# Gate and up slabs of a two-layer decoder trunk as one Strassen step each

## The edit

Of each FFN the first pair of slabs stays as it was. Each of the other 20 slabs now brings, for one block of 128 hidden features, both the gate and the up columns: a 2 x 2 of weight blocks (half of the model dimension x gate or up) against a 2 x 2 of token blocks (half of the model dimension x 256 tokens). It is multiplied in Winograd's form of Strassen's step. `sums_13`, `sum_2` and `sum_4` form four sums of weight blocks on VectorE per slab; `plain_blocks` and `plain_low` split the three plain blocks that are used, `sums_13`/`low_13` and `sums_24`/`low_24` split the sums. `token_sums` forms four sums of token blocks once per FFN from unrounded tokens (`xr`, copied by ScalarE from the turned tiles at three of the four FFNs). TensorE makes seven products (`seven`), each 4 x 3 matmuls of 256 tokens; two of them accumulate onto an earlier product's bank. VectorE then adds the products to the four output blocks (`us`, `cs`), partly from ScalarE's copies `p1c` and `p5c`. The hidden activation is kept in full (`hp`), and its split into `hh` and `hl` is made during the last such slab and the down slabs. Weight buffers are three instead of two; the sums always use the same one, and the plain blocks alternate between the other two. A slab is loaded by four DMAs with rows of 128 columns instead of two with rows of 256. The diff, cut:

```diff
@@ -94,15 +94,32 @@
         xh = place("xh", [P, KD, SEQ], F32R)
         xl = place("xl", [P, KD, SEQ], F32R)
         raw = [place(f"raw{i}", [P, 2048]) for i in range(2)]
-        wh = [place(f"wh{i}", [P, 2048], F32R) for i in range(2)]
-        wl = [place(f"wl{i}", [P, 2048], F32R) for i in range(2)]
+        wh_at = top[0]
+        wh = [place(f"wh{i}", [P, 2048], F32R) for i in range(3)]
+        wl = [place(f"wl{i}", [P, 2048], F32R) for i in range(3)]
         big_at = top[0]
-        hh = place("hh", [P, KF, SEQ], F32R)
         hl = place("hl", [P, KF, SEQ], F32R)
+        top[0] += int(44.25 * KB1)
 
         def big(name, kb, shape, dt=F32):
             return at(name, shape, dt, big_at + int(kb * KB1))
 
+
+        hp = big("hp", 0, [P, KF, SEQ])
+
+        def hh_at(c):
+
+            return 84.25 + 2 * (c - 4) if c in (4, 5) else 60 + 2 * c if c < 4 else 68.25 + 2 * (c - 6) if c < 14 else 44 + 2 * (c - 14)
+
+        hh = [big(f"hh{c}", hh_at(c), [P, SEQ], F32R) for c in range(KF)]
+        sums_hi = [big(f"sum_hi{i}", kb, [P, 4, 256], F32R) for i, kb in enumerate((44, 52, 68.25, 76.25))]
+        sums_lo = [big(f"sum_lo{i}", kb + 4, [P, 4, 256], F32R) for i, kb in enumerate((44, 52, 68.25, 76.25))]
+        sums_x = [big(f"sum_x{i}", 20 + 4 * i, [P, 4, 256]) for i in range(4)]
+        xr = [big(f"xr{i}", 68.25 + 8 * i, [P, KD, 256]) for i in range(2)]
+        tw = big("tw", 60, [P, 4, 512])
+        p1c = big("p1c", 84.25, [P, 256])
+        p5c = big("p5c", 85.25, [P, 256])
+        us = big("us", 86.25, [P, 2, 256])
 
         q = big("q", 0, [P, 4, SEQ])
         kT = big("kT", 8, [P, SEQ])
...
@@ -176,7 +192,7 @@
         lnw = tmp("lnw", 0, [P, D])
         lnb = tmp("lnb", 4, [P, D])
         sil = [tmp(f"sil{i}", 2 * i, [P, SEQ]) for i in range(2)]
-        hp = [tmp(f"hp{i}", 4 + 2 * i, [P, SEQ]) for i in range(2)]
+        cs = tmp("cs", 4, [P, 3, 256])
 
         positions_in = tmp("positions_in", 8, [P, SEQ], I32)
         turns = tmp("turns", 8, [P, SEQ])
...
@@ -373,8 +405,42 @@
                 return 4, 512
             return 8, 256
 
+        def in_sums(g):
+
+            n = g % S_LAYER
+            if n >= S_FFN + S_MIX:
+                n -= S_FFN + S_MIX
+            return 2 <= n < KF
+
         def loads_of(g):
-            return {S_FFN: 3, S_FFN + 1: 3, S_FFN + 2: 2, S_FFN + 3: 2}.get(g % S_LAYER, 1)
+            return 2 if in_sums(g) else {S_FFN: 3, S_FFN + 1: 3, S_FFN + 2: 2, S_FFN + 3: 2}.get(g % S_LAYER, 1)
+
...
@@ -451,6 +517,15 @@
             def gate_up(g, gu, layer, j, i):
                 load(g, tiles(gu, layer)[:, :, i * 256 + j * DFF:i * 256 + j * DFF + 256])
 
+            def gate_and_up(g, gu, layer, c):
+
+                slot = g % 2
+                sp.wait_ge(w_lo.sem, 2 * g - 2)
+                w = tiles(gu, layer)
+                for i, (half_, j) in enumerate(((0, 1), (0, 0), (1, 1), (1, 0))):
+                    sp.dma_start(raw[slot][:, 512 * i:512 * i + 512].rearrange("p (k c) -> p k c", c=P),
+                                 w[:, 4 * half_:4 * half_ + 4, c * P + j * DFF:c * P + j * DFF + P]).then_inc(raw_in[slot][half_].sem, 16)
+
             def rows(layer, j):
...
@@ -461,17 +536,17 @@
             def ffn(layer, f, gu, down, begun=0):
                 n0 = layer * S_LAYER + f * (S_FFN + S_MIX)
                 wd = tiles(down, layer)
-                for i in range(KF // 2):
-                    for j in range(2):
-                        if 2 * i + j >= begun:
-                            gate_up(n0 + 2 * i + j, gu, layer, j, i)
+                for j in range(begun, 2):
+                    gate_up(n0 + j, gu, layer, j, 0)
+                for c in range(2, KF):
+                    gate_and_up(n0 + c, gu, layer, c)
...
@@ -582,6 +657,10 @@
 
                 for b in range(2):
                     act.wait_ge(turned.sem, turn(v, t, b))
+                    if v % 3 != 1:
+                        act.activation(xr[t // 2][:, 4 * b:4 * b + 4, P * (t % 2):P * (t % 2) + P],
+                                       sd[:, 2 * (t % 2) + b, :].rearrange("p (c t) -> p c t", c=4),
+                                       ACT.Copy).then_inc(*o.up(xraw_ready))
                     act.activation(xh[:, 4 * b:4 * b + 4, P * t:P * t + P],
                                    sd[:, 2 * (t % 2) + b, :].rearrange("p (c t) -> p c t", c=4),
                                    ACT.Copy).then_inc(*o.up(xhi_ready))
...
@@ -629,23 +708,82 @@
                     high(L + 1, 2)
                     high(L + 1, 3)
 
+            def plain_blocks(g):
+
+                act.wait_ge(slab_done.sem, g - 1)
+                for h in range(2):
+                    act.wait_ge(raw_in[g % 2][h].sem, arrived[g])
+                act.activation(wh[sum_blocks(g)[1]][:, 0:1536], raw[g % 2][:, 512:2048], ACT.Copy).then_inc(*o.up(w_hi))
+
+            def sums_13(g, first):
+
+                if first:
+                    act.wait_ge(slab_done.sem, g - 1)
+                else:
+                    act.wait_ge(product.sem, sum_product(g - 1, 2))
+                act.wait_ge(t13_ready.sem, sum_no(g) + 1)
+                act.activation(wh[sum_blocks(g)[0]][:, 0:1024], tw[:, 0:2, :].rearrange("p a c -> p (a c)"),
+                               ACT.Copy).then_inc(*o.up(t13_hi))
+
+            def sums_24(g, first):
+
+                if not first:
+                    act.wait_ge(product.sem, sum_product(g - 1, 4))
+                act.wait_ge(t4_ready.sem, sum_no(g) + 1)
+                act.activation(wh[sum_blocks(g)[0]][:, 1024:2048], tw[:, 2:4, :].rearrange("p a c -> p (a c)"),
+                               ACT.Copy).then_inc(*o.up(w_hi))
+
+            def hidden_high(layer, f, c):
+
+                act.wait_ge(hid_f.sem, hid_f.val(layer, 22 * f + c + 1))
+                act.activation(hh[c][:, :], hp[:, c, :], ACT.Copy).then_inc(*o.up(hid_h))
+
             def ffn(layer, f):
                 n0 = layer * S_LAYER + f * (S_FFN + S_MIX)
-                for i in range(KF // 2):
-                    split(n0 + 2 * i + 2)
-                    act.wait_ge(slab_done.sem, n0 + 2 * i + 1)
-                    if n0 + i:
-
-                        act.wait_ge(hid_f.sem, hid_f.val(layer, 22 * f + 2 * i))
-                    for m in range(2):
-                        act.activation(sil[m][:, :], pm[m][:, :], ACT.Silu).then_inc(*o.up(silu_ready))
-                    for m in range(2):
-                        act.wait_ge(hid_f.sem, hid_f.val(layer, 22 * f + 2 * i + m + 1))
-                        act.activation(hh[:, 2 * i + m, :], hp[m][:, :], ACT.Copy).then_inc(*o.up(hid_h))
-                    split(n0 + 2 * i + 3)
+                v = 2 * layer + f
+                for i in (0, 1):
+                    act.wait_ge(sum_ready.sem, 4 * v + i + 1)
+                    act.activation(sums_hi[i][:, :, :], sums_x[i][:, :, :], ACT.Copy).then_inc(*o.up(sum_hi_ready))
+                plain_blocks(n0 + 2)
+                for i in (2, 3):
+                    act.wait_ge(sum_ready.sem, 4 * v + i + 1)
+                    act.activation(sums_hi[i][:, :, :], sums_x[i][:, :, :], ACT.Copy).then_inc(*o.up(sum_hi_ready))
+                sums_13(n0 + 2, True)
+                sums_24(n0 + 2, True)
+                act.wait_ge(slab_done.sem, n0 + 1)
+                for m in range(2):
...
+                        plain_blocks(g + 1)
+                    act.wait_ge(product.sem, sum_product(g, 0))
+                    act.activation(p1c[:, :], bank(0)[:, 0:256], ACT.Copy).then_inc(*o.up(p1_copied))
+                    act.wait_ge(product.sem, sum_product(g, 1))
+                    act.activation(p5c[:, :], bank(1)[:, 256:512], ACT.Copy).then_inc(*o.up(p5_copied))
+                    if n + 1 < KF:
+                        sums_13(g + 1, False)
+                        sums_24(g + 1, False)
+                    else:
+                        split(g + 1)
+                        act.wait_ge(w_lo.sem, 2 * g + 2)
+                        for c in range(4):
+                            hidden_high(layer, f, c)
+                    act.wait_ge(c21_ready.sem, sum_no(g) + 1)
+                    act.wait_ge(hid_f.sem, hid_f.val(layer, 22 * f + n))
+                    act.activation(sil[0][:, 256:512], cs[:, 0, :], ACT.Silu).then_inc(*o.up(silu_ready))
+                    act.wait_ge(slab_done.sem, g + 1)
+                    act.activation(sil[0][:, 0:256], bank(0)[:, 0:256], ACT.Silu).then_inc(*o.up(silu_ready))
+                split(n0 + KF + 1)
+                act.wait_ge(hid_f.sem, hid_f.val(layer, 22 * f + KF))
+                for c in range(4, 8):
+                    hidden_high(layer, f, c)
                 if f == 0:
                     act.wait_ge(kb_ready.sem, kb_ready.val(layer, 1))
                 for j in range(1, 10):
+                    for c in range(4 * j + 4, min(4 * j + 8, KF)):
+                        hidden_high(layer, f, c)
                     split(n0 + KF + j + 1)
```

(237 more changed lines are left out.)

12 lines of the change are left out of this document (3 added, 9 removed).

## The computation

```python
D_MODEL = 1024; SEQ = 512; DEPTH = 2; D_FF = 2816

def swiglu(x, w_gu, w_down):
    g, u = jnp.split(x @ w_gu, 2, axis=-1)
    return (jax.nn.silu(g) * u) @ w_down

def reference(x, ...):
    for l in range(DEPTH):
        x = layer_norm(ALPHA * x + 0.5 * swiglu(x, ffn1_w_gu[l], ffn1_w_down[l]), ln_w[l, 0], ln_b[l, 0])
        mix = hybrid_mixer(x, ...)
        x = layer_norm(ALPHA * x + mix, ln_w[l, 1], ln_b[l, 1])
        x = layer_norm(ALPHA * x + 0.5 * swiglu(x, ffn2_w_gu[l], ffn2_w_down[l]), ln_w[l, 2], ln_b[l, 2])
    return x
```

## The kernel as it stood

| | before |
|---|---|
| time, median of 3 runs | 2398.78 us |
| span of the profiled execution | 2396.8 us |
| TensorE matmul busy | 2383.4 us, 99%, 11536 instructions |
| VectorE busy | 1057.2 us, 44%, 1590 instructions |
| ScalarE busy | 758.1 us, 32%, 1137 instructions |
| DMA | 246.58 MB, mean 103 GB/s |
| granted TensorE clock, 40 slices | 9 tenths or more in each |

### Its profile

The page is one execution under the profiler, slowest core; times in us unless marked ns, Lnnn a source line. Parts: engine busy times, 40 slices in busy tenths (PEclk is TensorE's granted clock), DMA queues, the critical chain, the costliest instruction groups (busy, mean ns, idle before and its releaser), DMA issues.

```text
span 2396.8 us, 27107 instructions
## 1 busy us (share of the span) xinstructions
PE 2383.4 (99%) x11536; PEld 2004.0 (84%) x11536; DVE 1057.2 (44%) x1590; ACT 758.1 (32%) x1137; POOL 16.8 (1%) x16
## 2 busy tenths in 40 slices
PE   8999999999999999999999999999999999999998
PEld 8888888888888888888888888888888888888887
DVE  4333246554554643332543332465455647333324
ACT  4222123434442332222232221243344433322211
POOL 0000200000000000000000000000000000000000
PEclk9999999999999999999999999999999999999999
DMA  5332434323223332233232332343223323232232
GB/s 168 105 98 95 145 103 125 93 78 98 88 92 123 115 105 97 88 106 106 88 106 91 103 104 90 103 132 94 87 93 97 104 91 136 93 99 95 90 118 74
DMA packets 210536, 246.58 MB, mean 103 GB/s; under 512 B 10576, under 2 KB 172400, under 8 KB 210416
## 3 DMA queue, kind: packets, MB, share of 16 engines
q1 hardware_dynamic: 209872, 244.33, 31.2%
q10 hardware_dynamic: 544, 0.52, 0.1%
HBM read 238.51 MB, written 6.31 MB: 102 GB/s over the span
## 4 chain that ended last, share of the span: by engine, by line
PE 99%; DVE 0%; DMA 0%; DVEq 0%; ACT 0%; issue 0%
PE main L1340 22%; PE main L1342 22%; PE main L1341 22%; PE main L1440 5%; PE main L1442 5%; PE main L1441 5%; PE side L1441 4%; PE side L1440 4%; PE side L1442 4%; PE main L1423 1%; PE main L1424 1%; PE main L1425 1%; PE side L1360 1%; PE side L1586 0%; PE main L1565 0%; PE side L1542 0%
## 5 line engine op out<-in xcount | busy, mean ns | idle before, releaser
L851 DVE TENSOR_TENSOR wl<-raw,wh 128x1024 fp32r<-128x1024 f32 (+2 forms) x437 | 494.3, 1174 | 794.4 <-ACT wh L574 794.1
L1340 PE MATMUL main<-xh,wh 128*128 128x512 f32 x2128 | 833.2, 392 | 0.0
L1342 PE MATMUL main<-xl,wh 128*128 128x512 f32 x2128 | 829.2, 390 | 0.0
L1341 PE MATMUL main<-xh,wl 128*128 128x512 f32 x2128 | 829.0, 390 | 0.0
L574 ACT ACTIVATE wh<-raw 128x1024 fp32r<-128x1024 f32 (+2 forms) x437 | 420.8, 1014 | 674.8 <-PE main L1342 290.4
L1342 PEld LDWEIGHTS main<-xl,wh 128*128 128x128 f32 x2128 | 399.6, 188 | 83.2
L1340 PEld LDWEIGHTS main<-xh,wh 128*128 128x128 f32 x2128 | 399.6, 188 | 83.0 <-issue 0.3
L1341 PEld LDWEIGHTS main<-xh,wl 128*128 128x128 f32 x2128 | 399.8, 188 | 81.5
L964 DVE SCALAR_TENSOR_TENSOR hp<-main,sil 128x512 f32<-128x512 f32 x88 | 56.7, 687 | 306.3 <-PE main L1342 297.0
L644 ACT ACTIVATE hh<-hp 128x512 fp32r<-128x512 f32 x88 | 54.1, 633 | 353.5 <-DVE hp L964 353.5
L1440 PE MATMUL main<-wh,hh 128*128 128x512 f32 x352 | 137.7, 391 | 0.0
(11 more groups left out here) (246 smaller groups left out, 2175.4 us busy)
## 6 DMA issues: line engine op xcount, KB each, us to landing
raw<-gu SPq DMA_DIRECT2D x173, 512.0 KB, 4.6
raw<-w_in SPq DMA_DIRECT2D x100, 512.0 KB, 4.7
raw<-down SPq DMA_DIRECT2D x80, 512.0 KB, 4.2
raw<-w_branch SPq DMA_DIRECT2D x24, 512.0 KB, 4.1
raw<-w_out SPq DMA_DIRECT2D x16, 512.0 KB, 4.2
raw<-w_in SPq DMA_DIRECT2D x28, 256.0 KB, 3.4
raw<-down SPq DMA_DIRECT2D x16, 256.0 KB, 3.1
spill<-xt SPq DMA_DIRECT2D x8, 512.0 KB, 6.6
```

The lines of the kernel that those rows point to most:

```text
L851: ins = V.tensor_tensor(put(wl[slot]), get(raw[slot]), f32(put(wh[slot])), ALU.subtract)
L1340: T.matmul(out, hi, rh(k), start=k == 0, stop=False)
L1341: T.matmul(out, lo, rh(k), start=False, stop=False)
L1342: ins = T.matmul(out, hi, rl(k), start=False, stop=k == kk - 1)
```

## Forecast, written ahead of the run

The prediction took TensorE to bound the kernel from start to end and summed 2398.8 - 59 (slabs) + 10 (FFN starts) + 7 (raw copies, waits) = 2357 us, with 2338 to 2392 us in 8 of 10 cases.

## Timing with the edit

Run time went down by 1.5%.

The changed kernel takes 2361.57 us (median of four runs, 2360.67 to 2362.68) against 2398.69 us of the kernel before in the same session: a ratio of 0.9845, with a 95% interval of 0.9831 to 0.9859. That is 37 us less. The profiled execution spans 2360.9 us, before 2396.8 us.

The account below looks back on a forecast made before the run.

Parts of the forecast that it names:

- TensorE bounds the slabs, at 84 steps of 0.120 us: 80 gate and up slabs: 10.1 us of TensorE each instead of 10.8, 0.74 us saved per slab, 59 us in all.
- A matmul costs some 13 ns beside its columns: Gate and up slabs: with this cost per matmul, seven eighths of the columns save 0.74 us of 10.8, not 1.35.
- VectorE needs about 8.7 us a slab: New slabs: eleven added VectorE instructions take about 8.7 us against TensorE's 10.1, so TensorE stays the limit by a small margin.
- The low part of the last two weight sums: Latest hand-over to TensorE in a new slab, expected about 3 us before the product that needs it.
- The rival with instructions that do not overlap: New slabs: with 0.2 us per ScalarE hand-over, VectorE takes 11.6 us; about 2470 us in all; any slower result had 0.15.
- TensorE waits 2 to 3 us at each FFN start: Four FFN starts: token sums and low parts take VectorE about 9.5 us; TensorE waits 10 us in all.
- Raw copies on ScalarE and more waits inside a slab: Three raw copies per boundary and added waits within slabs: another 5 to 8 us, entered in the sum as 7.

## Looking back

### Why the prediction was right, and where a term was off

The forecast was 2357 us, the measurement 2361.57. The main cause of the gain is shown: in the new form a gate and up slab takes TensorE 10.08 us instead of 10.88, since seven products of 256 tokens replace eight, and 80 slabs give back 64.1 us. Of this 27.7 us go again at the four FFN starts, to a wait of TensorE and to the slower clock behind it. The mechanism of the saving was forecast right; that of the loss was not, and the sum came out close partly by luck.

- **TensorE bounds the slabs, at 84 steps of 0.120 us.** Right, and to the digit. The saving was put at 0.74 us a slab, from a plain slab of 10.8 us that was read from seven steps of a rounded timeline; over whole stages it was 10.88 and 0.80, so this term was 64 and not 59 us.
- **A matmul costs some 13 ns beside its columns, so one eighth fewer products do not give one eighth less time.** Right. With the old slabs cut into matmuls of 256 tokens and nothing else changed, the kernel took 2449.88 us, 51.0 us more than before. The step is 226.7 ns for 512 columns (10.88 / 48) and 120 for 256, and 2 x 120 - 226.7 = 13.3 ns. The Trainium skill (TensorE: Matmul & The Clock Gate, section "Wait — 56ns, not 53.3ns?") states the form of this, columns over the clock and a fixed cost per matmul that shows only at the full clock, and puts the cost at about 2.5 ns for bf16. The trace agrees in form and not in size for these fp32r matmuls: the measured 13.3 ns decides here. At 1.2 GHz the step was 0.213 us for 256 columns, which is the columns alone, as the page has it.
- **VectorE needs about 8.7 us a slab and stays off the path.** Right. One instruction more per slab (0.60 us) moved the time by 1.2 us; three more moved it by 26.4, with a slab of 10.62 us, so that VectorE's own need is 8.82 us (10.62 less 3 x 0.60). ScalarE was put at 5 us and takes 5.1. The low part of the last two weight sums, forecast to be ready about 3 us before its product, was 3.24 us early. The rival with instructions that do not overlap and 11.6 us a slab is ruled out by the same rows.
- **TensorE waits 2 to 3 us at each FFN start, for the backlog of token sums.** Here the size and the reason failed. It was 4.2 to 4.7 us, 18.3 in all instead of 10, and not the sums' low parts ended the wait: the first product, which reads none of them, waits for the first pair's hidden product (Silu of gate times up), behind a guard that in later slabs keeps a PSUM bank from being overwritten too early. That product stands last in VectorE's order behind fourteen splits and sums, and the Silu that it reads is ready only 0.33 us before, because ScalarE makes it behind the high part of the last weight sums and a table load of 1.28 us. I had followed the data of each product and not the guards in front of it. Without that wait in the first Strassen slab the kernel took 2335.83 us, 25.7 us less, with VectorE's work and order as they were, and the data of the sums held TensorE for 0.34 us at three FFN starts, 1.0 us in all. How the 4.2 to 4.7 us divide between the two engines' orders no run shows.
- **Raw copies on ScalarE and more waits inside a slab, 5 to 8 us.** These cost nothing that the trace shows: a slab is 84 bare steps, and at the three later FFNs, the only ones with raw copies (eight each, where three were forecast), the first pair of slabs takes 24.77 to 24.78 us in both kernels. What was there instead, and absent from the sum, is 9.4 us of matmuls at 1.2 GHz: behind each idle stretch of some 4.5 us the granted clock was 0.50 for about 5 us. The term came out near in size for a wrong reason, and the larger slab saving (5 us) offset more than half of the longer wait (8 us). Both are luck.

### What to carry to other kernels

When a change trades fewer products for smaller matmuls, price it by the distance between starts at the new size: half the columns cost 53% of the step here, so an eighth fewer products gave 7% of the slab. Where a helper engine gets much new work, look at the steady stretch and at its first instance apart, and follow for the first instance every wait of the main engine, bank reuse too, to its place in the order of every engine on the way to it (here VectorE and, almost level with it, ScalarE); a guard that is right for later rounds can be needless in the first, where the instruction waited for reads other banks than the next products write. An idle stretch of the matmul engine may be charged twice, once as idle time and once as slow matmuls that count as busy.

### What was not expected of the hardware

- A stretch of 4.2 to 4.7 us without matmuls was followed each time by 23 to 28 matmuls at 0.213 us (granted clock 0.50), 2.2 to 2.6 us lost. The Trainium skill (TensorE: Matmul & The Clock Gate, section "What's actually happening") tells of the half-rate level after idle time; the trace agrees, with 0.50 in the window from 855.6 to 860.5 us. The short waits in 48 slabs of the kernel with three more VectorE instructions (0.24 us on average, 0.6 at most) came at no such price: its mean clock was 0.993, as with one more.
- Idle time in the list of an engine understates its slack: VectorE showed 0.93 us per slab and had 1.26 (10.08 - 8.82), because its instructions overlap when nothing holds them.
